# Moving the second layer norm's scalings and additions to other steps of the gate/up stage

**Profile.** One profiled execution on the slowest core, in us unless ns is written; L12 is line 12 of the kernel. 1 busy time (PEld: TensorE's weight loads), 2 busy tenths in 40 slices (PEclk: granted clock), 3 DMA queues, 4 the chain that ended last, 5 costly groups with the idle time before them and its releaser, 6 DMA issues.

```text
span 1665.4 us, 27364 instructions; the slowest of 8 cores (1654.2 to 1665.4 us)
## 1 busy us (share of the span) xinstructions
PE 1497.8 (90%) x8265; PEld 710.8 (43%) x8265; DVE 1173.7 (70%) x2270; ACT 860.5 (52%) x1470; POOL 74.6 (4%) x86
## 2 busy tenths in 40 slices
PE   4655686989999999999999999999999999997998
PEld 1223333434544444434543454444543454344543
DVE  2776764666887688967887688868796688764435
ACT  2944444852576346751686257643775168624210
POOL 4021000000000000000000000000000000000000
PEclk9868698999999999999999999999999999998999
DMA  9999995577167544675157614754267605762631
GB/s 143 196 121 128 147 117 107 153 202 154 21 168 228 163 90 120 205 200 127 39 175 233 147 35 135 238 153 101 83 193 218 133 30 174 229 181 64 225 114 57
DMA packets 96118, 239.26 MB, mean 144 GB/s; under 512 B 16004, under 2 KB 35588, under 8 KB 95240
## 3 DMA queue, kind: packets, MB, share of 16 engines
q1 hardware_dynamic: 62696, 176.45, 33.1%
q0 software_dynamic: 33280, 61.07, 26.3%
HBM read 246.70 MB, written 37.10 MB: 170 GB/s over the span
## 4 chain that ended last, share of the span: by engine, by line
PE 68%; DVE 10%; issue 8%; ACT 7%; DMA 5%; DVEq 1%; SPq 0%; another core or an unknown queue 0%; ACTq 0%; POOL 0%; POOLq 0%
PE ps L751 13%; PE ps L766 13%; PE ps L781 11%; PE ps L446 9%; PE ps L826 6%; DMA wgu<-wgu_b 3%; PE ps L492 3%; PE ps L802 3%; PE ps L496 2%; DVE xh L1292 1%; DMA w_in_sb<-w_in 1%; ACT pg_sb L1101 1%; PE ps L688 1%; DVE pg_sb L1719 1%; PE ps L843 1%
## 5 line engine op out<-in xcount | busy, mean ns | idle before, releaser
L751 PE MATMUL ps<-h1T,wgu 128*128 128x512 bf16 (+1 forms) x1408 | 337.0, 379 | 20.2 <-DMA wgu<-wgu_b 17.4
L766 PE MATMUL ps<-h1T,wgu 128*128 128x512 bf16 (+1 forms) x1408 | 336.2, 379 | 10.8 <-DVE hidT L1670 10.8
L781 PE MATMUL ps<-wdn,hidT 128*128 128x512 bf16 x1232 | 283.0, 379 | 7.1 <-DVE hidT L1670 4.3
L1670 DVE TENSOR_TENSOR hidT<-hs_sb,ps 128x512 bf16<-128x512 f32 x176 | 120.4, 684 | 145.1 <-PE ps L766 93.8
L751 PEld LDWEIGHTS ps<-h1T,wgu 128*128 128x128 bf16 x1408 | 137.0, 98 | 182.9 <-issue 27.6
L766 PEld LDWEIGHTS ps<-h1T,wgu 128*128 128x128 bf16 x1408 | 137.1, 98 | 176.9 <-issue 18.7
L781 PEld LDWEIGHTS ps<-wdn,hidT 128*128 128x128 bf16 x1232 | 114.1, 98 | 143.1 <-issue 22.4
L446 PE MATMUL ps<-hidT,w_in_sb 128*128 128x512 bf16 x736 | 167.4, 384 | 8.3 <-DMA hidT<-xmainT 5.5
L1292 DVE SCALAR_TENSOR_TENSOR xh<-xh,st,vrow_sb 128x1024 f32<-128x1024 f32 (+2 forms) x133 | 168.2, 1274 | 8.1 <-DVE st L1656 0.9
L1157 ACT ACTIVATE hs_sb<-ps 128x512 f32<-128x512 f32 x176 | 104.9, 596 | 121.1 <-PE ps L751 61.5
L826 PE MATMUL ps<-w_out_sb,mix_sb 128*128 128x512 bf16 (+1 forms) x528 | 118.9, 387 | 0.8 <-ACT mix_sb L1111 0.8
(11 more groups left out here) (290 smaller groups left out, 2092.3 us busy)
## 6 DMA issues: line engine op xcount, KB each, us to landing
wgu<-wgu_b SPq DMA_DIRECT2D x176, 512.0 KB, 4.1
wdn<-wdn_b SPq DMA_DIRECT2D x154, 256.0 KB, 3.6
xh<-xmain POOLq DMA_DIRECT2D x32, 512.0 KB, 6.4
yp<-xh SPq DMA_DIRECT2D x31, 512.0 KB, 5.9
xh<-vrow_sb SPq DMA_DIRECT2D x28, 512.0 KB, 6.2
wgu_b<-w_gu POOLq DMA_DIRECT2D x6, 1536.0 KB, 105.9
hidT<-xmainT POOLq DMA_DIRECT2D x8, 1024.0 KB, 21.1
hidT<-xpreT POOLq DMA_DIRECT2D x7, 1024.0 KB, 16.9
```

The costliest lines, as they stand in the source:

```text
L751: m = pe.matmul(bG[:, o:512], wgu[:, sl, 0, k, :], h1T[:, k, o:512], start=k == 0, stop=k == 7)
L766: m = pe.matmul(bU[:, o:512], wgu[:, sl, 1, k, :], h1T[:, k, o:512], start=k == 0, stop=k == 7)
L781: m = pe.matmul(ps[s][:, :], hidT[:, f, s * 128:(s + 1) * 128], wdn[:, i % 4, f2, :], start=f == 0, stop=f == NF - 1)
L1670: ve.tensor_tensor(hidT[:, f, :], sg[:, f % 2, :], ps[(2 * f + 1) % 4][:, :], ALU.mult).then_inc(*f_v.tick(T, f, "HD"))
```

**Timings so far.**

- time, median of 3 runs: 1668.05 us (1667.69 to 1703.34)
- the profiled execution's own time: 1667.01 us
- its span: 1665.4 us on the slowest core, 1654.2 on the fastest
- TensorE busy: 90%
- VectorE busy: 70%
- chain that ended last: PE 68%, DVE 10%, issue 8%, ACT 7%, DMA 5%
- loads of wgu (512 KB), issue to landing: median 4.1 us, 176 of them
- stores of yp (512 KB), issue to landing: median 5.9 us, 31 of them
- idle of TensorE ahead of the up matmuls (line 766): 10.8 us for VectorE's hidT, 11 times
- idle of TensorE ahead of the gate matmuls (line 751): 17.4 us for the load of wgu, 6 times

**Reference program.**

```python
def decoder_layer(x, ...):
    z = x @ w_in + b_in                                   # 1024 -> 1792
    xr, gate, q, k, v = split(z)
    xc = causal_conv([history, xr])                       # width 4, 512 channels
    lru_out = rg_lru(xc)                                  # gates, then h = a*h + u along the sequence
    y_lru = gelu(gate) * lru_out
    y_attn = window_attention(rope(q), rope(k), v)        # window 128, sinks
    mixed = concat(rms_norm(y_lru), rms_norm(y_attn))
    h1 = layer_norm(ALPHA * x + mixed @ w_out + b_out, ln1)
    hid = silu(h1 @ w_gate) * (h1 @ w_up)                 # 1024 -> 2816
    return layer_norm(ALPHA * h1 + hid @ w_down, ln2)     # the second layer norm
```

**Modification.** Only the steps change at which VectorE does the scaling (`LN2_MUL`) and the addition (`LN2_ADD`) of each of the four row blocks, and the steps of SyncE's program at which two of the blocks are stored. Nothing is computed differently. The convolutions of the tile stay at steps 0, 1, 17 and 18 (`M_CONV`), those of the prefix at 2 and 9 (`P_CONV`).

```diff
-LN2_MUL = (7, 7, 11, 14)
-LN2_ADD = (10, 11, 15, 17)
-Y_STORE = (14, 15, 19, 21)
+LN2_MUL = (7, 7, 15, 19)
+LN2_ADD = (11, 11, 19, 20)
+Y_STORE = (14, 15, 20, 21)
 X_GU, X_DN = (18, 20, None, None), (None, None, 4, 7)
 DN_AHEAD = 20
```

**Predicted.** TensorE was taken to bound the gate/up stage, with short idles late in it. Later starts of step 21, 3.2 us in four tiles and 2 us in two, sum to 17 us with the gain inside: 1685 us, range 1670 to 1697 us.

**Outcome.** Slower: a run takes 1.6% more time than it did.

| | before | after |
|---|---|---|
| time, median | 1668.05 us in the first three runs | 1694.99 us (1692.77 to 1699.1, 4 runs) |
| ratio after/before | | 1.0165, 95% interval 1.0129 to 1.0202 |
| span of the slowest core in the profile | 1665.4 us | 1691.8 us |
| mean granted clock, slowest core | 0.963 | 0.953 |

Some runs of a kernel take longer, with a lower clock on the cores of one die; the ratio leaves out the two long ones among four runs of the kernel before (1703.34 and 1813.36 us) and the medians of a whole set do not, so ratios here, not medians, compare the kernels. The change made the kernel 1.65% slower, about 27 us. The span of the slowest core grew by 26.4 us.

What follows compares the result with a forecast made beforehand.

Steps and rivals of the forecast that it cites:

- chain of waits: Gate/up steps 19 to 21: block 2's store waits for its addition, step 21's weights stand behind it, TensorE starts late.
- TensorE's wait for VectorE's product of step 17: Ahead of step 19's up matmuls: the 1.49 us wait in tile 10 nearly closes; about 9 us gained over six tiles.
- the store holds back the weights of step 21: SyncE, tile 10: store issued after block 2's addition ends near 711.2, weights near 711.6, against 704.57 before.
- TensorE starts step 21 later: Tiles 9 to 14: 3.2 us later in each of four tiles, 2 us in two; 17 us, gain included.
- The step that failed: Six tiles, start of step 21: its delay, 17 us in sum with the gain inside, gives 1685 us.
- The other side: Step 21: addition done before SyncE reaches the store, or load lands under 4 us; only the 9 us gain left, 1659 us.

**Why the size of the prediction was wrong, though its direction and its chain of waits were right.**

**The main cause.** SyncE issues its transfers in program order. The second layer norm adds up four row blocks, 0 to 3, at chosen steps of the 22 gate/up steps of a tile. The change put the addition of block 2 at VectorE's step 19, behind the convolution of step 18, and its store, which has to wait for that addition, ahead of the load of step 21's weights. SyncE stood 6.6 us in the store's wait in tile 10, the weights were issued 7.2 us after their buffer was free, and TensorE waited 3.20 to 5.74 us for them in each of the six tiles that hold both the convolutions and the layer norm (9 to 14). With only that store put behind the load, the changed kernel fell from 1694.99 to 1667.2 us (ratio to the kernel before 0.9981 instead of 1.0165). With only that addition moved to step 19, and its store to step 20, the kernel before rose to 1714.49 us (ratio 1.0262).

**What the prediction had.** It said that TensorE's wait for VectorE's product of step 17 nearly closes, a gain of 9 us: the waits of this kind fell from 10.8 to 1.6 us. It said that the store holds back the weights of step 21 until about 77.0 us after the start of the tile's gate/up stage (711.6 us in the trace before, where this stage begins at 634.57): in tile 10 they were issued after 77.1 us (714.25, in a stage that began at 637.13). It said that TensorE starts step 21 later by about 3.2 us in four tiles and 2 us in two, 17 us in sum with the gain already taken off: measured from the start of each stage it was 1.1 to 4.1 us, 16.2 us in sum.

**The step that failed** is the last one: it took this later start, 17 us, for the whole cost, and left the work behind the wait at its old length without a reason. TensorE's clock fell to 0.50 behind the wait in tile 10, and the stretch from step 21's start to the down stage took 11.0 us longer over the six tiles. The sum had no such term. With it, 16.2 + 11.0 = 27.2 us, against 26.4 us of span and about 27 us by the ratio. With matmuls of no use in the wait, the weights as late as ever, the kernel took 1686.05 us (ratio 1.0097 instead of 1.0165, about 11 us less), close to the forecast 1685. That the measured 1694.99 us still lay between the forecast bounds, 1670 and 1697 us, is luck: they were wide enough for a forgotten term. The forecast change was 17 us and the measured 27.

The Trainium skill, "TensorE: Matmul & The Clock Gate", Part 1, says of this clock: "the default state is throttled, and activity releases the throttle." This case agrees: 0.50 behind 3.20 us of idle in tile 10, 1.00 with the wait filled. It does not follow from the length of the idle alone: tile 11 waited 3.23 us and stayed at 1.00.

**The other side was priced wrongly too.** The prediction said that if the weights came in time the 9 us gain would be left, 1659 us. With the store behind the load SyncE issued them in time, and the kernel took 1667.2 us, about 3 us under the kernel before by the ratio, because the load still landed 8.8 to 10.3 us after its issue, behind four loads of wdn and one of the residual (1.5 MB together). The trace of the kernel before had shown it: in tile 10 issued at 704.57, and step 21 still 1.30 us late at 715.21, and in all six tiles the load had needed 8.7 to 10.4 us. Issued on time was not in time. With the 1.5 MB behind the load as well, the time was 1653.77 us, and step 21 waited in no tile.

In sum: moving the store alone to step 20 costs about 6 us (ratio 1.0036), by its place ahead of the load; the rest comes only when it must wait there for the late addition. How the 27 us divide between the two inside the changed kernel was not measured by itself.

**What to carry to other kernels.**

When an operation is moved, ask which queue waits for its result and what stands behind that wait in program order: an addition moved by four steps on an engine with slack delayed a load for another engine. Price an idle of TensorE as its length plus what the rows behind it may take at the lower clock (here in five tiles of six, 1.3 to 2.9 us each), and check that the next limit (here the landing of the same load) lies further off than the gain. In a queue with bytes waiting, put the transfer that is needed first in front, and the ones with slack behind.

**What the runs showed of the hardware that was not expected.**

- Idles of 3.20 and 3.23 us ahead of the same step left the clock at 0.50 in one tile and at 1.00 in the next; 5.74 us gave 0.51 for the following 3.6 us. With only the store put behind the load, shorter idles were followed by a lower clock as well: 0.64 over the 3.6 us behind 2.68 us and 0.60 behind 2.82 us, but 1.00 behind 1.94 us. Idles of 1.15 and 1.30 us before the change cost nothing beyond themselves.
- The 512 KB load of wgu took 4.4 to 6.3 us after the change, when it was issued behind SyncE's stand (4.4 us in tile 10, where the DMA engines' busy share was 0.05 from 714.15 to 714.60 us), and 8.8 to 10.3 us when issued at once behind 1.5 MB (the changed kernel with only the store put behind the load; 9.0 us in tile 12). So some of a late issue is won back: 7.2 us late at the issue was 3.20 us of waiting. The Trainium skill, "DMA: Bandwidth & Descriptors", in "Queues, rings and completion order", says that on each DMA engine the descriptors of one issuing engine's row are consumed in ring order; the 9.0 us behind 1.5 MB agree with it.
